# Loading for the first norm alone, and expert rows fetched from the scalar engine's queue

**Profiler page.** The page is one execution under the profiler, slowest core; times in us unless marked ns, Lnnn a source line. Parts: engine busy times, 40 slices in busy tenths (PEclk is TensorE's granted clock), DMA queues, the critical chain, the costliest instruction groups (busy, mean ns, idle before and its releaser), DMA issues. The chain is left out here.

```text
span 2889.7 us, 35668 instructions
## 1 busy us (share of the span) xinstructions
PE 2450.0 (85%) x14206; PEld 1660.3 (57%) x14206; DVE 1120.7 (39%) x2401; ACT 527.0 (18%) x1030; POOL 48.9 (2%) x45
## 2 busy tenths in 40 slices
PE   4998867879996569999875979999969998789886
PEld 3887767768885434454863444444437556644443
DVE  1266134220002039994565034544440544223223
ACT  1032311000001010013310021111121655121111
POOL 0000022000000000000000000000000000000000
PEclk9999889989997789999877979999979999889997
DMA  5442410334433832554002229998952212569993
GB/s 183 145 146 99 159 42 1 103 102 144 148 117 120 294 114 73 189 175 175 1 0 98 77 98 373 370 370 286 385 194 70 88 44 73 211 248 377 372 359 111
DMA packets 303694, 486.70 MB, mean 168 GB/s; under 512 B 12802, under 2 KB 183732, under 8 KB 303412
## 3 DMA queue, kind: packets, MB, share of 16 engines
q1 hardware_dynamic: 296768, 477.35, 47.0%
q0 software_dynamic: 1728, 6.29, 0.6%
q10 hardware_dynamic: 5044, 0.93, 0.2%
HBM read 468.28 MB, written 16.25 MB: 168 GB/s over the span
## 5 line engine op out<-in xcount | busy, mean ns | idle before, releaser
L1741 PE MATMUL bank<-hn,weights 128*128 128x512 f32 x640 | 279.9, 598 | 8.8 <-PEq L164 8.8
L1741 PEld LDWEIGHTS bank<-hn,weights 128*128 128x128 f32 x640 | 121.7, 191 | 159.7 <-issue 159.6
L2877 PE MATMUL bank<-hn,weights 128*128 128x512 f32 (+1 forms) x512 | 175.3, 501 | 20.8 <-ACT forget L2788 18.0
L1814 DVE SCALAR_TENSOR_TENSOR conv_sum<-mixer_then_weights_ahead,vec,conv_sum 128x572 f32<-128x572 f32 x240 | 174.8, 808 | 0.0
L481 PE MATMUL bank<-u,weights 128*128 128x256 f32 x768 | 171.8, 381 | 1.3 <-PEq L164 1.3
L2465 PE MATMUL bank<-hn,expert_out 64*128 64x512 f32 (+1 forms) x656 | 158.3, 560 | 12.9 <-DVE x_both L3024 8.2
L3023 DVE SCALAR_TENSOR_TENSOR x_both<-bank,mod,x_both 128x256 f32<-128x256 f32 x184 | 88.2, 480 | 197.0 <-PE bank L2465 196.8
L2454 PE MATMUL bank<-weights,gathered 128*64 128x256 f32 x1344 | 161.3, 383 | 1.4 <-issue 1.4
L481 PEld LDWEIGHTS bank<-u,weights 128*128 128x128 f32 x768 | 145.7, 191 | 25.5 <-issue 6.5
L1375 PE MATMUL bank<-u,weights 128*128 128x256 f32 x704 | 154.7, 383 | 4.6 <-PEq L164 4.6
L2877 PEld LDWEIGHTS bank<-hn,weights 128*128 128x128 f32 x512 | 98.3, 195 | 90.4 <-issue 62.1
(11 more groups left out here) (496 smaller groups left out, 3376.2 us busy)
## 6 DMA issues: line engine op xcount, KB each, us to landing
weights<-in_mod_w SPq DMA_DIRECT2D x48, 1024.0 KB, 8.8
weights<-in_moe_w_gate SPq DMA_DIRECT2D x42, 1024.0 KB, 11.3
weights<-in_moe_w_up SPq DMA_DIRECT2D x42, 1024.0 KB, 12.3
weights<-in_moe_w_down SPq DMA_DIRECT2D x42, 1024.0 KB, 12.6
weights<-in_w_in SPq DMA_DIRECT2D x36, 1024.0 KB, 4.8
weights<-in_ab_w_in SPq DMA_DIRECT2D x20, 1024.0 KB, 5.1
mixer_then_weights_ahead<-in_moe_w_gate SPq DMA_DIRECT2D x20, 1024.0 KB, 12.2
mixer_then_weights_ahead<-in_moe_w_up SPq DMA_DIRECT2D x20, 1024.0 KB, 13.3
```

What stands on the lines that cost most here:

```text
L1741: last = pe.matmul(tile_bank(n)[:, :], unit[:, k, lane * P:(lane + 1) * P], hn[:, k, :], start=k == 0, stop=k == DC - 1)
L1814: ins = dve.scalar_tensor_tensor(s, x, w, s, ALU.mult, ALU.add)
L2877: last = pe.matmul(bank, units[key][:, k, lane * P:(lane + 1) * P], hn[:, k, cols], start=k == 0, stop=k == DC - 1)
```

**Old kernel.**

- median of 3 runs: 2893.12 us (2892.88 to 2895.7)
- the profiled execution: 2891.57 us, span 2889.7 us
- granted TensorE clock, mean: 0.914 of full speed
- TensorE busy: 2450.0 us, 85%
- VectorE busy: 1120.7 us, 39%
- ScalarE busy: 527.0 us, 18%
- `x` (1 MB), from its issue to landing: 8.0 us
- layer 1's sixteen experts on TensorE: about 2560 us to 2825 us, last unit held ahead used at 2821.3 us
- read from HBM, written: 468.28 MB, 16.25 MB

**Computes.**

```python
def first_block(x, ...):
    u = rms_norm(h, ln_pre_mix[i])          # h = x
    proj = u @ w_in[i]                      # 1024 -> 9232
    qkv_b = jax.nn.silu(causal_depthwise_conv(qkv_b, conv_w[i]))
    ...                                     # attention, gated delta rule, feed-forward

def moe(h, router_w, router_b, w_gate, w_up, w_down):
    ...                                     # two of 16 experts per token
    def expert(acc, p):
        wg, wu, wd, gate_col = p
        y = (jax.nn.silu(t @ wg) * (t @ wu)) @ wd
        return acc + gate_col[:, None] * y, None
```

**Patch.** The stage `start` now loads only the first two constants, `x` and the gain of the first norm, and begins two weight units. The other four units, the rest of the constants and the context tokens are begun by SP inside the first norm's stage; the other vector rows and the small tensors are begun by the scalar engine beside `project_loop`. A second `turn` (`turn_rest`) with the remaining six groups stands behind `project_loop`. The buffer of the z gates holds the raw tokens and rows until then. In the expert stage the row transfers leave SP's list; the scalar engine begins them, right behind its copy of the transposed tokens.

```diff
-    def first(self, sp):
+    def first(self, sp, units):
 
         _, per, source = self.plans[0]
-        for j in range(min(SLOTS, per)):
+        for j in units:
...
-def project_loop(kit, x, T, iterations, evacuate):
+def project_loop(kit, x, T, iterations, evacuate, beside):
...
+        @block.scalar
+        def _(act):
+            beside(act)
...
-def start(kit, inp, const, x_out, ctx_out, small):
-
-
-    nc = kit.nc
-    with ExitStack() as mem:
-        rows = mem.enter_context(kit.sb("vector_rows", [P, VTILES, P]))
-        x, ctx = [mem.enter_context(kit.sb(n, [P, 2, D])) for n in ("x_tokens", "ctx_tokens")]
-        with stage(nc, "rows_zeroed", "rows_loaded", "others_loaded") as (block, rows_zeroed, rows_loaded, others_loaded):
...
-                sp.wait_ge(others_loaded, 64)
-                sp.wait_ge(rows_loaded, 16 * len(PIECES))
-                kit.feed.first(sp)
...
+FIRST_CONST = 2 * P
+
+
+def start(kit, inp, const, rows, x, x_out):
+
+
+    with stage(kit.nc, "rows_zeroed", "const_loaded", "x_loaded", "gain_loaded") as (block, rows_zeroed, const_loaded, x_loaded, gain_loaded):
+        assert CONST_AT["ident"] == (0, P) and CONST_AT["ones"] == (P, P)
+        name, first, count, tile, row = PIECES[0]
+        assert name == "ln_pre_mix" and count == DC and row == 0
+
+        @block.sync
+        def _(sp):
+            sp.dma_start(kit.const[:, 0:FIRST_CONST], const[:, 0:FIRST_CONST]).then_inc(const_loaded, 16)
+            sp.dma_start(x[:, :, :], inp["x"][0].rearrange("(t p) d -> p t d", p=P)).then_inc(x_loaded, 16)
+            kit.feed.first(sp, range(2))
+            sp.wait_ge(const_loaded, 16)
+            sp.wait_ge(x_loaded, 16)
+
+        @block.vector
+        def _(dve):
+            dve.memset(rows[:, :, :], 0.0).then_inc(rows_zeroed, 1)
+
+        @block.scalar
+        def _(act):
+            act.wait_ge(rows_zeroed, 1)
+            act.dma_start(rows[row:row + count, tile, :], rows_of(name, inp[name])[first:first + count]).then_inc(gain_loaded, 16)
+            act.wait_ge(gain_loaded, 16)
+    turn(kit, [([x[:, t, (c + j) * P:(c + j + 1) * P] for j in range(2) for t in range(2)], x_out(c)) for c in range(0, DC, 2)]
+         + [([rows[0:DC, 0, :]], kit.vec[:, 0:DC])])
+
+
+def start_rest(kit, inp, const, rows, ctx, small):
+
+    def sync(sp):
+        kit.feed.first(sp, range(2, SLOTS))
+        sp.dma_start(kit.const[:, FIRST_CONST:KEPT_WORDS], const[:, FIRST_CONST:KEPT_WORDS]).then_inc(kit.rest_loaded, 16)
+        sp.dma_start(ctx[:, :, :], inp["ctx_2"][0].rearrange("(t p) d -> p t d", p=P)).then_inc(kit.rest_loaded, 16)
+        sp.dma_start(kit.const_first[:, :], const[:, KEPT_WORDS:CONST_WORDS]).then_inc(kit.rest_loaded, 16)
+
+    def scalar(act):
+        for name, first, count, tile, row in PIECES[1:]:
+            act.dma_start(rows[row:row + count, tile, :], rows_of(name, inp[name])[first:first + count]).then_inc(kit.rest_loaded, 16)
+        for name, (tensor, src) in small.items():
+            act.dma_start(tensor[:, :, :] if len(tensor.shape) == 3 else tensor[:, :], src).then_inc(kit.small_loaded, 16)
+        act.wait_ge(kit.rest_loaded, 16 * (len(PIECES) - 1 + 3))
+
+    return sync, scalar
+
+
+def turn_rest(kit, rows, ctx, ctx_out):
+
+    groups = []
+    for a in range(0, VTILES, 4):
+        b = min(a + 4, VTILES)
+        groups.append(([rows[:, t, :] for t in range(a, b)], kit.vec[:, a * P:b * P]))
+    groups += [([ctx[:, t, (c + j) * P:(c + j + 1) * P] for j in range(2) for t in range(2)], ctx_out(c)) for c in range(0, DC, 2)]
+    turn(kit, groups)
...
-        rmsnorm(kit, h, [(slice(0, SEQ), lambda c: u[:, c, :], lambda c: kit.col("ln_pre_mix", c), None, None)])
+        rmsnorm(kit, h, [(slice(0, SEQ), lambda c: u[:, c, :], lambda c: kit.col("ln_pre_mix", c), None, None)], loads=rest[0])
...
-                qkv[:, bass.ds(i * 12 + n, 1), :].rearrange("p a b -> p (a b)"), ps, 1.0, None, ALU.mult))
+                qkv[:, bass.ds(i * 12 + n, 1), :].rearrange("p a b -> p (a b)"), ps, 1.0, None, ALU.mult), rest[1])
+            rest_turned()
...
                 for u in range(RING, UNITS):
-                    at = (u - 8) // SLOTS
-                    if (u - 8) % SLOTS == 0 and at >= BY_PRODUCTS:
-                        if at == BY_PRODUCTS:
-                            sp.wait_ge(rows_written, 16 * 2 * NT)
-                        sp.wait_ge(x_turned, at)
-                        load_rows(sp, at)
                     sp.wait_ge(used, u - RING + 1)
                     if u % RING < SLOTS:
                         load_main(sp, u % RING, ahead_unit(inp, layer, u))
@@ -2399,22 +2417,13 @@
                 last = last_over(sp)
                 e = sp.value_load(table[0:1, EXPERTS:EXPERTS + 1], min_val=0, max_val=EXPERTS - 1)
                 for j in range(SLOTS):
-                    if j == 2:
-                        sp.wait_ge(x_turned, EXPERTS - 1)
-                        load_rows(sp, EXPERTS - 1)
                     sp.wait_ge(used, UNITS + j - RING + 1)
                     load_main(sp, j, expert_unit(inp, layer, e, j))
-                for at in (EXPERTS, EXPERTS + 1):
-                    sp.wait_ge(x_turned, at)
-                    load_rows(sp, at)
                 with sp.Fori(0, last) as i:
                     e = sp.value_load(table[0:1, bass.ds(i + (EXPERTS + 1), 1)], min_val=0, max_val=EXPERTS - 1)
                     for j in range(SLOTS):
                         sp.wait_ge(used, i * SLOTS + (UNITS + j + 1))
                         load_main(sp, j, expert_unit(inp, layer, e, j))
-                        if j == 4:
-                            sp.wait_ge(x_turned, i + (EXPERTS + 2))
-                            load_rows(sp, i + (EXPERTS + 2))
                 feed.run_ahead(sp, SLOTS, lambda j: sp.wait_ge(used, last * SLOTS + (UNITS + j + 1)))
 
             @block.tensor
@@ -2502,6 +2511,7 @@
                 last = last_over(pe)
                 with pe.Fori(0, last + 1) as i:
                     item(i + EXPERTS, i + (EXPERTS - 1), i)
+                pe.wait_ge(row_loaded, last * 32 + 32 * (EXPERTS + 3 - BY_PRODUCTS))
                 for m in range(4):
                     scatter(last + EXPERTS, m)
 
@@ -2516,6 +2526,10 @@
                 def copy_turned(at):
                     act.wait_ge(x_turned, at + 1)
                     act.copy(xg[:, :, :, :].rearrange("p c a s -> p (c a s)"), x_bank[:, :]).then_inc(x_copied, 1)
+                    if not by_products(at + 1):
+                        if isinstance(at, int) and at + 1 == BY_PRODUCTS:
+                            act.wait_ge(rows_written, 16 * 2 * NT)
+                        load_rows(act, at + 1)
...
-            start(kit, inp, const, lambda c: h[:, c:c + 2, :], lambda c: x2[:, c:c + 2, 0:SEQ], small)
-            first_block(kit, inp, h, mem)
+            zg = early.enter_context(kit.sb("loaded_rows_then_z_gates", [P, 24, SEQ]))
+            x, ctx = [zg[:, at:at + DC, :].rearrange("p c n -> p (c n)").rearrange("p (t d) -> p t d", t=2) for at in (0, DC)]
+            rows = zg[:, 16:16 + VTILES // 2, :].rearrange("p c (a n) -> p (c a) n", n=P)
+            start(kit, inp, const, rows, x, lambda c: h[:, c:c + 2, :])
+            first_block(kit, inp, h, mem, zg, start_rest(kit, inp, const, rows, ctx, small),
+                        lambda: turn_rest(kit, rows, ctx, lambda c: x2[:, c:c + 2, 0:SEQ]))
```

More of the change, by code:

```diff
@@ L263, in __init__ @@
         self.small_loaded = hold(nc.semaphore("small_loaded"))
+        self.rest_loaded = hold(nc.semaphore("rest_loaded"))
         self.token_rows = nc.dram_tensor("token_rows", (MOST_ROWS, D), F32, kind="Internal").ap()
@@ L1465, in _, with first_block @@
             program(dve, Signal(vsem))
-def first_block(kit, inp, h, mem0):
+def first_block(kit, inp, h, mem0, zg, rest, rest_turned):
     nc = kit.nc
@@ L1474, in first_block @@
         u, ya = new("u", DC), new("y_a", DC)
-        rmsnorm(kit, h, [(slice(0, SEQ), lambda c: u[:, c, :], lambda c: kit.col("ln_pre_mix", c), None, None)])
+        rmsnorm(kit, h, [(slice(0, SEQ), lambda c: u[:, c, :], lambda c: kit.col("ln_pre_mix", c), None, None)], loads=rest[0])
         ux = lambda k: u[:, k, :]
-        ob, zg = new("o_b", DC), new("z_gates", 24)
+        ob = new("o_b", DC)
         with ExitStack() as m2:
```

**Effect.** New time over old: 0.982, so faster.

The changed kernel takes 2841.14 us (median of 4 runs, 2838.61 to 2845.71) against 2893.04 us: a ratio of 0.982, 95% interval 0.9803 to 0.9837, so 52 us less. The profiled execution spans 2839.1 us instead of 2889.7.

What follows compares the result with a forecast made beforehand. The prediction took the start, with nothing computed until 30.95 us, and TensorE's 28.8 us of waits for expert rows behind queued weights as the cost: 2893 - 13 - 18 = 2862 us, range 2846 to 2880.

Steps and rivals of the forecast that it cites:

- 13 us were forecast: Start: projection at 31 instead of 49.89 us, a gain of 19; less the serial second turn, 13 us net.
- Work was forecast to start near 10 us: First stage: waits for `x` alone, which landed 8.0 us after issue, so the turn starts near 10 us.
- The turn was to take 6 us: First stage: with five groups instead of ten, the turn starts near 10 and the norm near 16 us.
- the 4 us added: First norm's stage: its end waits for SP's four units and three more loads; projection at 31 instead of 27 us.
- The second turn was put at 6 us: Behind the projection: serial again, context transposes 1.9 us, with other groups, copies and barriers about 6 us.
- 18 of 28.8 us of waits were to come back: Expert stages: rows on their own queue land in time, but some wait turns into waits for weights; 18 us back.
- The way to slower: Expert stages: scalar's issues block before copies the next scatter needs, 3 us in some 37 items; 2991 us, slower 0.04.

**Why the prediction was right in direction and 21 us too high.**

The gain has two independent causes. The stage ahead of the first norm no longer waits for loads and begins that this norm does not need, which brings the stage behind the first projection forward by 22.2 us (136.79 to 114.56). And the expert rows no longer share a queue with the backlog of weights, which shortens layer 1's expert stage from 295.8 to 269.5 us. Each was measured alone: the new start by itself gave 26 us (2868.7 against 2894.98), the rows by themselves 31 us (2863.99 against 2894.98).

The forecast had both mechanisms and missed on sizes. About 9 of its 21 us were missed at the start, where four terms were too large, and about 10 in the expert stages, where 26.3 us came in layer 1 and 1.8 in layer 0 instead of 18, since the slower matmuls behind the waits were put at nothing. The last 2 are not located.

*Start: 13 us were forecast, 22.2 came.* Work was forecast to start near 10 us and started at 7.26: `x` landed 5.0 us after its issue, not 8.0. Ahead of it stood 128 KB of constants instead of 1232 KB; the 1104 KB less are about 3 us at the 370 GB/s that the kernel before moved in its expert stage, an estimate that no run tested alone. The turn was to take 6 us and took 5.1. The largest error was the 4 us added because SP, with four weight units and three more loads to begin inside the norm's stage, would hold that stage open: SP was done at 21.4 us, the norm at 22.3, so this cost nothing. The second turn was put at 6 us and cost 3.9. Together these make the 9 us.

That begins can hold a stage open was true of the kernel before: with two of the six begins left in the first stage and four moved into the norm's, and nothing else changed, the kernel took 2884.28 us, 10.7 less, and the projection began 9.8 us earlier. The term was put on the wrong stage: SP was held up for 2.6 to 4.4 us by each of the last three of the six units begun at once, but the norm's stage had time for such begins, with 0.9 us to spare.

*Experts: 18 of 28.8 us of waits were to come back.* For the waits this was right. In layer 1's expert stage 24.2 us of waits for rows went and 6.9 us of waits for weights came, 17.3 net; in layer 0's 4.6 us went and one of 3.0 came, which the change itself added for rows begun past the last item. That is 18.9 us in all. What the prediction put at nothing is the clock behind the waits. Behind a wait of 3.12 us the sixteen matmuls of the down projection took 5.35 us, where the same sixteen take 3.65 without one; the granted clock was 0.72 of full speed over the 6 us behind the wait, so TensorE ran part of them at the lower of its two levels, 1.2 instead of 2.4 GHz. Five of the eleven waits were followed by such a group. Over the stage the matmuls were busy for 268.75 us before and 259.07 after, the same 1814 of them: 9.7 us that no list of waits shows. With the rows moved alone, these down projections took 65.84 us instead of 74.47. The Trainium skill (TensorE: Matmul & The Clock Gate, part 1, "The HAM clock gate") says that the clock gate passes either half or all of the pulses, by how busy the engine has been recently; this trace agrees, with single matmuls of this line between 592 and 1116 ns.

*Why the rows came late before.* Not because SP began them late: SP's begins started within 0.1 us of the transposes that free the buffer in 16 of 17 items, as the scalar engine's do. But SP's pair of begins took 6.2 to 7.2 us in the items that were waited for, and the rows landed 16.4 to 17.7 us behind the transposes. On the scalar engine's queue the pair takes 1.1 to 1.5 us and the rows land after 6.3 to 8.3 us, while the DMA engines are as busy as before (a share of 1.04). From issue to landing the medians are 10.3 and 6.0 us. Nor are earlier weights the cause: in the stage before, no wait of TensorE for weights was there to be removed. A run with SP made to wait again for the transposes took 2843.06 us, but those waits held no weight back, so it adds little. The Trainium skill (DMA: Bandwidth & Descriptors, "Queues, rings and completion order") says that each DMA engine takes the descriptors of one queue in order and turns between the queues that have work. The 10.3 and 6.0 us agree with that.

*The way to slower* that was named, issues on the scalar engine held up for 6.5 us as SP's longest were, did not happen: the longest took 0.62 us.

*Not settled.* Whether another engine's queue would serve as well as the scalar engine's, or fewer weight units begun ahead of the rows on SP's own, was not tried. Why SP's begins take so long behind many others is not shown. The two parts alone add up to 57 us where the change gave 52; their intervals, 23 to 33 and 27 to 37 us, are wide enough for that, and the lead drifts by some us between the two places: with the new start alone, the lead in the profiled execution was 21.7 us behind the second turn and 15.7 where layer 1's experts begin. This was not followed up.

**What to carry to other kernels.**

A small transfer that an engine needs soon should not share a queue with a backlog of large ones; here it cost eleven waits in one stage although everything had been begun an item ahead. Price a wait of TensorE of some microseconds not by its length alone but also by the matmuls behind it: here 17 us of net waits brought 26, by slow matmuls behind five of the eleven. And count what each stage's barrier waits for, begins of transfers included: six begins kept SP busy for 13 us after the data that it waited for were there (16.94 to 30.1), and with two in their place work started 11.2 us earlier (19.76 instead of 30.95), while the other four cost next to nothing in a later stage (11.8 us instead of 11.5).

**What the runs showed of the hardware that had not been expected.**

A busy share of the DMA engines of 1.04 did not go with one rate. From 2560 to 2810 us the kernel before moved 370 GB/s at that share, from 352 to 390 in single stretches of 20 us at 1.04 or 1.05, and the changed kernel moved more at the same share (windows view, the stage up to 2785 us):

```profile
2543.60:2785.00 241.40, 235.02 (x1668) 119.20 (x1664) 75.91 (x192) 37.40 (x81) 0.00 (x0) 1.00 1.04 386
```

So the rate of such a stretch was not a ceiling for the next version of the kernel. What raised it was not tested.
